# Old ffn rows and the last up columns transposed eight channel tiles at a time, and up's second half begun in two parts

## The chip, the cores and the metric

The kernel runs on one core of a Trainium2 chip. The metric is the device time of one launch in microseconds (us), the median of several runs. The core has five engines that run their own instruction lists and wait for each other through semaphores: PE (TensorE, matmuls and transposes), DVE (VectorE), ACT (ScalarE), POOL (GpSimd) and SP (SyncE, which only issues transfers here). In the profile PEld stands for PE's weight loads. Matmul results go to a memory of eight banks of 128 x 512 floats, called `ps` (or `pf` when it is viewed flat); everything else lies in on-chip tiles of 128 partitions.

## The reference, cut to what matters

One decoder layer works on 512 prompt rows and 64 sample rows (8 sequences of 8), 576 rows in all. After the attention and convolution part it ends with the channel mixer:

```python
def conv_ffn(z, hist, w_up, cw, cb, w_down):
    ext = jnp.concatenate([hist, z @ w_up], 1)
    h = causal_dwconv(ext, cw, cb)          # width 3
    g, v = jnp.split(h, 2, axis=-1)
    return (jax.nn.gelu(g, approximate=True) * v) @ w_down, ext[:, -(FFN_CONV_WIDTH - 1):]
...
    f, ffn_state = conv_ffn(rmsnorm(x, g_ffn_pre), ffn_hist, w_up, ffn_conv_w, ffn_conv_b, w_down)
    x = x + rmsnorm(f, g_ffn_post)
```

`w_up` is 1024 x 5632 and `w_down` 2816 x 1024. For the sample group `hist` is `state_ffn`, two old rows of 5632 for each of 8 sequences, so 16 rows. The last two rows of `ext` are outputs: `ffn_prompt` (2 x 5632) and `ffn_sample` (16 x 5632).

## The kernel before, in words

The order of work on each engine is written out by hand; each engine's block in the program is its queue, and semaphores tie the queues together. A weight tile goes through four hands: SP loads it into `raw` (two slots), ACT rounds it into a high part `wh`, DVE takes the difference as the low part `wl`, and PE multiplies three times (high by high, low by high, high by low, lines 1760 to 1762). PE gives the slot back with `slot_used`.

**Before up.** After the output projection each block of 128 rows is normalised and PE transposes it (`turn_z2`, line 2265); ACT and DVE split the transposed block into the high and low planes of `z2` (`z2_high` line 1221, `z2_low` line 1641). `z2` has two halves of 288 rows. The last block, number 3, belongs to the second half, and is split in two pieces, channel tiles 0 to 3 (piece 5) and channel tiles 4 to 7 (piece 6). DVE counts pieces in `z2_ok`. PE multiplies the first halves of up's first two column tiles, transposes block 3, transposes the 16 old ffn rows (line 2308) and then multiplies the second halves.

The old rows are loaded by POOL in one transfer into `sf`, 16 partitions of 5632 floats (line 841). Each of the 44 channel tiles is one transpose of 16 x 128 into 128 x 16. DVE copies all 44 results to `sfT` at once (line 1682), then clears two columns (`u_pad`), which ACT waits for before it enters the up loop.

**Up.** A loop over 22 steps takes two column tiles a step (gate and value). ACT copies the result to `u`, DVE puts the old rows in front, keeps the last columns in `ulast` (18 a tile: 2 of the prompt, 16 of the samples; lines 1701 and 1703) and convolves, ACT applies gelu, POOL multiplies, DVE writes `hp`.

**Down.** `token_major` multiplies `hp` by `w_down` in two halves of 512 columns, 11 weight tiles a half. After each of the first six weight tiles of the first half it calls `last_rows`, in which PE transposes eight tiles of `ulast` (the sixth time four) into 18 x 128 each, four to a bank of `LBANK`; ACT copies each bank, 18 x 512, to `ustage` (line 1276). When all 11 are copied, POOL stores the rows in two transfers (lines 857 and 858). PE waits for `ul_ev` before its second half uses those banks, and ACT and DVE wait for `ffn_out` before they overwrite `ustage`'s place.

Of the kernel before, what the change touches and what calls it, by code (L numbers as in the profile page):

```python
# [18 lines left out]
F32 = mybir.dt.float32  # L19
# [7 lines left out]
P = 128  # L27
D = 1024
KT = D // P
SEQ = 512  # L30
DB, DT = 8, 8
NS = DB * DT
NT = SEQ + NS
TT = 5
HALF = NT // 2
# [15 lines left out]
FF = 2816  # L51
FT = FF // P
FW = 3
UEXT = 2 + SEQ + DB * (2 + DT)
CEXT = UEXT - 2
# [30 lines left out]
S_UP = S_OUT + KT  # L86
# [116 lines left out]


DBANK = ((0, 1, 4, 5, 6), (2, 3, 7, 0, 1))
LBANK = (2, 3, 7)


def width(n):
# [5 lines left out]
def build_layer(nc, x_prompt, x_sample, cache_kv, state_kv_win, state_conv, state_ffn, page_table,  # L215
# [6 lines left out]
    with ctx:  # L222
        base = (nc.sbuf_base + 63) // 32 * 32

        def at(name, shape, dt, col):
            return nc.alloc_sbuf_tensor_at(name, shape, dt, offset=base + 4 * col)


        A = 0
        B = A + 2 * KT * NT  # L230
        C = B + 6 * 1024
# [59 lines left out]
        msum = at("msum", [P, 2, NT], F32, E + 4 * NT)  # L291

        hb = at("hb", [P, TT, D], F32, FV)
        sf = at("sf", [2 * DB, 2 * FF], F32, C)
        z2 = at("z2", [P, 2, 2, KT, HALF], F32R, A)
        wo1 = at("wo1", [P, 2, 2, 1024], F32R, A)
        wo2 = at("wo2", [P, 2, 2, 1024], F32R, A + 2 * KT * HALF)
# [9 lines left out]
        u = at("u", [P, 2, UEXT], F32, C + 2 * FT * NT)  # L307
        U2 = C + 2 * FT * NT + (2 * UEXT + 7) // 8 * 8
        cv = at("cv", [P, 2, CEXT], F32, U2)
        hs = at("hs", [P, NT], F32, U2 + 2 * CEXT)  # L310
        ulast = at("ulast", [P, 2 * FT, 18], F32, U2 + 2 * CEXT + NT)
        assert U2 + 2 * CEXT + NT + 2 * FT * 18 <= K - TT * D
        fb = at("fb", [P, TT, D], F32, A)
        ustage = at("ustage", [18, 2 * FF], F32, A + 2 * KT * NT - 2 * FF)
# [56 lines left out]
        def pair(q, a=0, b=NT, m=P):  # L371

            return pf[0:m, 1024 * q + LO + a:1024 * q + LO + b]
# [318 lines left out]
        def _(pool):  # L692
# [145 lines left out]
            pool.wait_ge(raw_in[(S_OUT + 7) % 2], raw_value(S_OUT + 7))  # L838
            pool.dma_start(gpost[:, :], g_mix_post[0].partition_broadcast(P)).then_inc(gp_in, 16)
            pool.wait_ge(kv_out, 16 * (4 * 2 + 1 + DB))  # L840
            pool.dma_start(sf[:, :], state_ffn[0].rearrange("b t f -> (b t) f")).then_inc(sf_in, 16)

            with pool.Fori(0, FT) as i:
                pool.wait_ge(h_ok, 2 * i + AHEAD)
# [8 lines left out]
                    ALU.mult).then_inc(h_mul, 1)  # L853
            pool.wait_ge(h_ok, 2 * FT + AHEAD)
            pool.dma_start(gpost2[:, :], g_ffn_post[0].partition_broadcast(P)).then_inc(gp2_in, 16)
            pool.wait_ge(ul_ev, 11)
            pool.dma_start(ffn_prompt[0, 0], ustage[0:2, :]).then_inc(ffn_out, 16)
            pool.dma_start(ffn_sample[0].rearrange("b t f -> (b t) f"), ustage[2:18, :]).then_inc(ffn_out, 16)
            pool.wait_ge(win_out, 16)
            pool.wait_ge(kv_out, 16 * (4 * 2 + 1 + DB))  # L860
            pool.wait_ge(cst_out, 16 * (1 + DB))
            pool.wait_ge(ffn_out, 32)

# [4 lines left out]
        def _(act):  # L868
# [401 lines left out]

            for kc in range(FT // 2):
                hi(S_DOWN + kc + 2)
                for q in range(2 * kc, min(2 * kc + 2, 11)):

                    act.wait_ge(ul_t, q + 1)
                    nc.scalar.copy(ustage[:, q * 512:(q + 1) * 512], ps[0:18, LBANK[q % 3], :]).then_inc(ul_ev, 1)
            act.wait_ge(ffn_out, 32)
            act.wait_ge(gp2_in, 16)

            def root4(i):  # L1280
# [25 lines left out]
        def _(dve):  # L1306
# [379 lines left out]
            with dve.Fori(0, FT) as i:  # L1686
                for j in range(2):
                    b = (S_UP + j) % 2
                    dve.wait_ge(hi_done, 2 * i + (S_UP + j + 3))
                    nc.vector.tensor_tensor(wl[:, b, :], raw[:, b, :], wh[:, b, :].bitcast(F32), ALU.subtract)\  # L1690
                        .then_inc(lo_done, 1)
                    t = i + FT * j
                    hist = u[:, j, 2 + SEQ:UEXT].rearrange("p (b t) -> p b t", t=DT + 2)

                    dve.wait_ge(cv_step, 6 * i + 3 * j + AHEAD)
                    nc.vector.tensor_scalar(hist[:, :, 0:2],
                                            sfT[:, bass.ds(t, 1), :].rearrange("p o (b t) -> p (o b) t", t=2),
                                            1.0, None, ALU.mult).then_inc(u_hist, 1)

                    dve.wait_ge(u_ev[j], 2 * i + 2 + AHEAD)  # L1700
                    nc.vector.tensor_scalar(ulast[:, bass.ds(t, 1), 0:2], u[:, j:j + 1, SEQ:SEQ + 2], 1.0, None,
                                            ALU.mult).then_inc(u_kept, 1)
                    nc.vector.tensor_scalar(
                        ulast[:, bass.ds(t, 1), 2:18].rearrange("p o (b t) -> p (o b) t", t=2),
                        hist[:, :, DT:DT + 2], 1.0, None, ALU.mult).then_inc(u_kept, 1)
# [21 lines left out]
            dve.wait_ge(ffn_out, 32)  # L1727
            def join(half):

                bank = DBANK[half][TT - 1]  # L1730
# [25 lines left out]
        def _(pe):  # L1756
            def three(out, a, b, start, stop):

                (ah, al), (bh, bl) = a, b
                nc.tensor.matmul(out, ah, bh, start=start, stop=False)  # L1760
                nc.tensor.matmul(out, ah, bl, start=False, stop=False)  # L1761
                return nc.tensor.matmul(out, al, bh, start=False, stop=stop)  # L1762
# [435 lines left out]
            def token_major(s0, kn, lhs_ok, taken, tile_done, after):  # L2198
# [19 lines left out]
                for half in range(2):  # L2218
                    for kc in range(kn // 2 - 2 * half):
                        s = s0 + half * (kn // 2) + kc  # L2220
                        pe.wait_ge(lo_done, s + 1)
                        pe.wait_ge(lhs_ok, 4 * kc + 4 + AHEAD)
                        for i in range(TT):
                            if half and kc == 0 and i == 0:
                                pe.wait_ge(ul_ev, 11)
# [76 lines left out]
            tile(0, S_UP % 2, 0, KT, z2, halves=(0,))  # L2302
            pe.wait_ge(z2_ok, 5)
            turn_z2(3)
            pe.wait_ge(sf_in, 16)
# [13 lines left out]

            def last_rows(half, kc):  # L2320

                if half or kc > 5:
# [3 lines left out]
                for q in range(2 * kc, min(2 * kc + 2, 11)):  # L2326
                    if q >= 3:
                        pe.wait_ge(ul_ev, q - 2)
                    for t in range(4):
                        mm = nc.tensor.transpose(ps[0:18, LBANK[q % 3], t * P:(t + 1) * P], ulast[:, 4 * q + t, :],  # L2330
                                                 ident[:, :])
                    mm.then_inc(ul_t, 1)

            pe.wait_ge(u_ev[0], 2 * FT + AHEAD)
            token_major(S_DOWN, FT, h_ok, d_ev, d_tile, last_rows)
# [29 lines left out]
```

## Time and profile before

| | us |
|---|---|
| runs shown | 929.21, 930.14, 930.69 |
| median | 930.14 |
| profiled execution | 929.37 |
| its span in the profile | 927.7 |
| PE busy | 905.4 (98%) |
| PE's share of the chain that ended last | 84% |
| PE transposes of the old ffn rows | 44, from 497.35 on |
| PE transposes of the last up columns | 44, between 781.88 and 818.5 |

Times inside the span are counted from its start. A matmul's duration in the profile is longer than the spacing at which PE starts matmuls, since they are pipelined; what an instruction costs PE is read from the starts.

### The profile page before, as it was taken

The page shows a single profiled execution, that of the slowest core. Times are in us where ns is not written, and L with a number is a line of the kernel's source. Part 1 is how long each engine was busy: PE and PEld are TensorE (multiplying, and loading weights), DVE is VectorE, ACT ScalarE, POOL GpSimd, SP SyncE. Part 2 cuts the span into 40 slices and gives each one's busy share as a digit, 9 for nine tenths or more (in the row PEclk, how much of TensorE's full clock was granted, in tenths as well). Part 3 has the DMA queues.
Part 4 walks back from the last instruction along what each step waited for, and adds up shares of the span by engine and source line. Part 5 has one row for each costly group of instructions (what it writes and reads, how often), then busy time and mean ns, then how long its engine had stood idle before and what let it go on. Part 6 is the DMA issues. An engine that isn't in the chain of part 4 may idle for free.

```text
span 927.7 us, 17627 instructions
## 1 busy us (share of the span) xinstructions
PE 905.4 (98%) x6692; PEld 839.5 (90%) x6692; DVE 568.2 (61%) x1024; ACT 405.3 (44%) x763; POOL 227.1 (24%) x287
## 2 busy tenths in 40 slices
PE   8889999998999999999999999999999999999996
PEld 7889999997888888899889999999999998888885
DVE  6257698998566664578286676676766765123225
ACT  6423263645454545532265455554455544223112
POOL 5863253464433543132000111101111011000000
PEclk9999999999999999999999999999999999999999
DMA  9676543322200001352702322322223223222222
GB/s 270 155 200 210 115 92 85 103 69 70 55 24 1 24 24 47 110 152 76 177 13 70 90 71 87 90 72 86 79 79 90 82 76 102 80 86 91 89 70 102
DMA packets 111760, 85.10 MB, mean 92 GB/s; under 512 B 13586, under 2 KB 98458, under 8 KB 111640
## 3 DMA queue, kind: packets, MB, share of 16 engines
q1 hardware_dynamic: 105317, 66.83, 25.5%
q0 software_dynamic: 4624, 15.19, 6.0%
q10 hardware_dynamic: 1765, 2.32, 0.8%
q8 instruction: 38, 0.62, 0.3%
q14 instruction: 16, 0.13, 0.0%
HBM read 79.24 MB, written 7.18 MB: 93 GB/s over the span
## 4 chain that ended last, share of the span: by engine, by line
PE 84%; DVE 7%; POOL 3%; issue 2%; ACT 1%; DMA 1%; POOLq 0%; DVEq 0%; ACTq 0%
PE ps L1760 23%; PE ps L1762 22%; PE ps L1761 22%; DVE yc L1377 4%; PE ps L2097 2%; PE ps L2070 2%; DVE wl L1310 2%; PE ps L2030 1%; PE ps L2208 1%; PE ps L2210 1%; PE ps L1847 1%; PE ps L2018 1%; PE ps L2091 1%; DMA ptab<-in_page_table_dram 1%; ACT wh L877 1%
## 5 line engine op out<-in xcount | busy, mean ns | idle before, releaser
L1760 PE MATMUL ps<-z,wh 128*128 128x288 f32 x704 | 208.6, 296 | 0.5 <-DVE z L1641 0.5
L1761 PE MATMUL ps<-z,wh 128*128 128x288 f32 x704 | 207.7, 295 | 0.0
L1762 PE MATMUL ps<-z,wl 128*128 128x288 f32 x704 | 207.0, 294 | 0.0
L1310 DVE TENSOR_TENSOR wl<-raw,wh 128x1024 fp32r<-128x1024 f32 x66 | 87.6, 1328 | 155.2 <-ACT wh L877 155.2
L1760 PE MATMUL ps<-zh,wh 128*128 128x288 f32 (+1 forms) x560 | 172.7, 308 | 3.2 <-ACT g L1071 1.8
L877 ACT CAST wh<-raw 128x1024 fp32r<-128x1024 f32 x66 | 68.5, 1039 | 229.1 <-PE ps L1762 125.2
L1762 PE MATMUL ps<-zh,wl 128*128 128x288 f32 (+1 forms) x560 | 165.2, 295 | 0.0
L1761 PE MATMUL ps<-zl,wh 128*128 128x288 f32 (+1 forms) x560 | 165.2, 295 | 0.0
L1762 PEld LDWEIGHTS ps<-z,wl 128*128 128x128 f32 x704 | 132.6, 188 | 0.0
L1760 PEld LDWEIGHTS ps<-z,wh 128*128 128x128 f32 x704 | 131.9, 187 | 0.6 <-issue 0.6
L1761 PEld LDWEIGHTS ps<-z,wh 128*128 128x128 f32 x704 | 132.2, 188 | 0.0
L1377 DVE SCALAR_TENSOR_TENSOR yc<-ext,par,yc 128x512 f32<-128x512 f32 (+1 forms) x180 | 115.0, 706 | 0.0
L1760 PEld LDWEIGHTS ps<-zh,wh 128*128 128x128 f32 (+1 forms) x560 | 104.1, 186 | 6.2 <-ACT g L1071 2.3
L1761 PEld LDWEIGHTS ps<-zl,wh 128*128 128x128 f32 (+1 forms) x560 | 104.3, 186 | 0.5
L1762 PEld LDWEIGHTS ps<-zh,wl 128*128 128x128 f32 (+1 forms) x560 | 104.0, 186 | 0.5
L1262 ACT CAST wh<-raw 128x1024 fp32r<-128x1024 f32 x44 | 46.2, 1049 | 132.4 <-PE ps L1762 132.4
L847 POOL TENSOR_TENSOR hs<-cv 128x512 f32<-128x512 f32 x22 | 28.4, 1290 | 292.0 <-DVE cv L1713 292.0
L1713 DVE SCALAR_TENSOR_TENSOR cv<-u,par,cv 128x592 f32<-128x592 f32 x88 | 73.5, 835 | 12.8 <-DVE cv L1709 0.2
L1690 DVE TENSOR_TENSOR wl<-raw,wh 128x1024 fp32r<-128x1024 f32 x44 | 53.8, 1223 | 32.0 <-ACT wh L1262 32.0
L1084 ACT ACTIVATE probs<-ps,nmax 128x512 f32<-128x512 f32 (+5 forms) x76 | 38.9, 517 | 71.5 <-PE ps L2070 59.2
L795 POOL TENSOR_TENSOR yc<-yc,cprod 128x576 f32<-128x576 f32 x30 | 54.1, 1805 | 65.0 <-ACT cprod L977 62.8
L1760 PE MATMUL ps<-wh,hp 128*128 128x512 f32 x176 | 69.1, 392 | 0.0
(313 smaller groups left out, 1624.7 us busy)
## 6 DMA issues: line engine op xcount, KB each, us to landing
raw<-in_w_up_dram SPq DMA_DIRECT2D x44, 512.0 KB, 3.8
raw<-in_w_in_dram SPq DMA_DIRECT2D x30, 512.0 KB, 4.0
raw<-in_w_down_dram SPq DMA_DIRECT2D x22, 512.0 KB, 3.6
raw<-in_w_out_dram SPq DMA_DIRECT2D x8, 512.0 KB, 3.6
page<-in_cache_kv_dram POOLq DMA_DIRECT2D x16, 192.0 KB, 2.8
x<-in_x_prompt_dram SPq DMA_DIRECT2D x4, 512.0 KB, 6.5
raw<-in_w_in_dram SPq DMA_DIRECT2D x8, 256.0 KB, 3.5
raw<-in_w_attn_out_dram SPq DMA_DIRECT2D x16, 128.0 KB, 3.1
```

What stands on the lines that cost most here:

```text
L795: nc.gpsimd.tensor_tensor(yc[:, CT - 1, :], yc[:, CT - 1, :], cprod[:, l % 3, :], ALU.add)\
L847: nc.gpsimd.tensor_tensor(hs[:, 0:SEQ], cv[:, 0, 0:SEQ], cv[:, 1, 0:SEQ], ALU.mult)\
L877: nc.scalar.copy(wh[:, s % 2, 0:n], raw[:, s % 2, 0:n]).then_inc(hi_done, 1)
L1084: nc.scalar.activation(probs_at[n % 4][:, j * k:(j + 1) * k], ps[:, n % 3, j * k:(j + 1) * k], ACT.Exp, bias=stats(nmax, n)[:, j:j + 1], a ...
L1262: nc.scalar.copy(wh[:, b, :], raw[:, b, :]).then_inc(hi_done, 1)
L1310: nc.vector.tensor_tensor(wl[:, s % 2, 0:n], raw[:, s % 2, 0:n], wh[:, s % 2, 0:n].bitcast(F32), ALU.subtract).then_inc(lo_done, 1)
L1377: nc.vector.scalar_tensor_tensor(dst, src, w, dst, ALU.mult, ALU.add)\
L1690: nc.vector.tensor_tensor(wl[:, b, :], raw[:, b, :], wh[:, b, :].bitcast(F32), ALU.subtract)\
L1713: nc.vector.scalar_tensor_tensor(cv[:, j, :], u[:, j, l:l + CEXT], par[:, bass.ds(t + P_FW + l * 2 * FT, 1)], cv[:, j, :], ALU.mult, ALU.a ...
L1760: nc.tensor.matmul(out, ah, bh, start=start, stop=False)
L1761: nc.tensor.matmul(out, ah, bl, start=False, stop=False)
L1762: return nc.tensor.matmul(out, al, bh, start=False, stop=stop)
```

## The change

`sf` becomes 128 partitions by six groups of 128 floats. Partition 16 j + r of group g holds row r of channel tile 8 g + j, so that one transpose of 128 x 128 turns eight channel tiles; the last group has four tiles (64 partitions). The load becomes six transfers. `ulast` keeps only the 16 sample columns of a tile and a new tile `uends` the two prompt columns, so that eight tiles of `ulast` lie side by side as 128 columns, and all 44 tiles of `uends` as 88. They are turned by six transposes and one, all after the first weight tile of down; ACT copies them in four pieces, and POOL stores them in one transfer for the prompt and six for the samples. PE begins the second half of up's first tile when piece 5 of `z2` is there, and waits for piece 6 only before channel tile 4.

```diff
-LBANK = (2, 3, 7)
+LBANK = (2, 3)
+ROW_GROUPS = [min(8, 2 * FT - 8 * g) for g in range((2 * FT + 7) // 8)]
...
-        sf = at("sf", [2 * DB, 2 * FF], F32, C)
+        sf = at("sf", [P, (2 * FT + 7) // 8, P], F32, C)
...
-        ulast = at("ulast", [P, 2 * FT, 18], F32, U2 + 2 * CEXT + NT)
+        ulast = at("ulast", [P, 2 * FT, 16], F32, U2 + 2 * CEXT + NT)
+        uends = at("uends", [P, 2 * FT, 2], F32, U2 + 2 * CEXT + NT + 2 * FT * 16)
...
-            pool.dma_start(sf[:, :], state_ffn[0].rearrange("b t f -> (b t) f")).then_inc(sf_in, 16)
+            for g in range((2 * FT + 7) // 8):
+                nt = min(8, 2 * FT - 8 * g)
+                v = state_ffn[0].rearrange("b t f -> (b t) f")[:, 8 * g * P:(8 * g + nt) * P]
+                pool.dma_start(sf[0:16 * nt, g, :], v.rearrange("r (j c) -> j r c", c=P)).then_inc(sf_in, 16)
...
-            pool.wait_ge(ul_ev, 11)
-            pool.dma_start(ffn_prompt[0, 0], ustage[0:2, :]).then_inc(ffn_out, 16)
-            pool.dma_start(ffn_sample[0].rearrange("b t f -> (b t) f"), ustage[2:18, :]).then_inc(ffn_out, 16)
+            pool.wait_ge(ul_ev, 4)
+            pool.dma_start(ffn_prompt[0, 0].rearrange("r (j c) -> j r c", c=P), ustage[0:4 * FT, 6, :]).then_inc(ffn_out, 16)
+            for g, nt in enumerate(ROW_GROUPS):
+                v = ffn_sample[0].rearrange("b t f -> (b t) f")[:, 8 * g * P:(8 * g + nt) * P]
+                pool.dma_start(v.rearrange("r (j c) -> j r c", c=P), ustage[0:16 * nt, g, :]).then_inc(ffn_out, 16)
...
-            for t in range(2 * FT):
-                mm = nc.tensor.transpose(pf[:, 2048 + 16 * t:2048 + 16 * (t + 1)], sf[:, t * P:(t + 1) * P],
-                                         ident[0:16, 0:16])
+            for g in range((2 * FT + 7) // 8):
+                m = 16 * min(8, 2 * FT - 8 * g)
+                mm = nc.tensor.transpose(pf[:, 2048 + P * g:2048 + P * g + m], sf[0:m, g, :], ident[0:m, 0:m])
             mm.then_inc(sf_t, 1)
-            pe.wait_ge(z2_ok, 7)
-            tile(0, S_UP % 2, 0, KT, z2, halves=(1,)).then_inc(slot_used, 1)
+            pe.wait_ge(z2_ok, 6)
+            for k in range(KT):
+                if k == KT // 2:
+                    pe.wait_ge(z2_ok, 7)
+                mm = three(pair(0, HALF, NT), (whk[:, S_UP % 2, k, :], wlk[:, S_UP % 2, k, :]),
+                           (z2[:, 1, 0, k, :], z2[:, 1, 1, k, :]), k == 0, k == KT - 1)
+            mm.then_inc(slot_used, 1)
```

The first place is PE's queue between the transposes of block 3 (`hb`) and up's second half. Before:

```order
L2265 MATMUL ps<-ident,hb 128x128 x7
L2308 MATMUL ps<-ident,sf 128x16 [waits o_ev,sf_in]
L2308 MATMUL ps<-ident,sf 128x16 x43
L1760 MATMUL ps<-z_108,wh 128x288 [waits z2_ok]
L1761 MATMUL ps<-z_108,wh 128x288
```

The same place after the change, where line 2280 is `turn_z2` and 1775 to 1777 are the three products:

```order
L2280 MATMUL ps<-ident,hb 128x128 x7
L2324 MATMUL ps<-ident,sf 128x128 [waits o_ev,sf_in]
L2324 MATMUL ps<-ident,sf 128x128 x4
L2324 MATMUL ps<-ident,sf 128x64
L1775 MATMUL ps<-z_108,wh 128x288 [waits z2_ok]
L1776 MATMUL ps<-z_108,wh 128x288
```

Six transposes stand where 44 stood. The wait for `z2_ok` in front of the products is now for six pieces, and a second one, for seven, stands twelve products later.

The second place is ACT's queue in down's first half, where the rounding of weight tiles (`wh`) alternates with the copies to `ustage`. Before, to the third weight tile, and the last copy:

```order
L877 CAST wh<-raw 128x1024 [waits slot_used,raw_in1]
L1276 COPY ustage<-ps 18x512 [waits ul_t] x2
L877 CAST wh<-raw 128x1024 [waits slot_used,raw_in0]
L1276 COPY ustage<-ps 18x512 [waits ul_t] x2
L877 CAST wh<-raw 128x1024 [waits slot_used,raw_in1]
L1276 COPY ustage<-ps 18x512 [waits ul_t] x2
```

After:

```order
L885 CAST wh<-raw 128x1024 [waits slot_used,raw_in1]
L1284 COPY ustage<-ps 128x512 [waits ul_t]
L1287 COPY ustage<-ps 128x128 [waits ul_t]
L1290 COPY ustage<-ps 64x128
L1291 COPY ustage<-ps 88x128
L885 CAST wh<-raw 128x1024 [waits slot_used,raw_in0]
L885 CAST wh<-raw 128x1024 [waits slot_used,raw_in1]
```

All copies now stand behind the first weight tile of this stretch. PE's queue has, after down's first weight tile, these rows in place of the six calls with eight or four transposes each:

```order
L2347 MATMUL ps<-ident,ulast 128x128 [waits u_ev1,u_kept]
L2347 MATMUL ps<-ident,ulast 128x128 x4
L2347 MATMUL ps<-ident,ulast 64x128
L2351 MATMUL ps<-ident,uends 88x128
L1775 MATMUL ps<-wh,hp 128x512 [waits h_ok,lo_done]
```

The next five weight tiles of down follow each other on PE with no transposes between them.

## Rows read from the trace of the kernel before

**Rows 1.** The page, shares of the chain that ended last, by engine

```profile
PE 84%; DVE 7%; POOL 3%; issue 2%; ACT 1%; DMA 1%; POOLq 0%; DVEq 0%; ACTq 0%
```

**Rows 2.** Busy time by stage: length, PE, PEld, DVE, ACT, POOL, PEclk, DMA, GB/s

```profile
520.00:776.00 256.00, 256.00 (x1921) 255.91 (x1920) 172.83 (x341) 131.26 (x181) 31.55 (x40) 1.00 0.28 83
776.00:820.00 44.00, 44.00 (x218) 35.81 (x217) 11.58 (x16) 14.85 (x22) 2.17 (x3) 1.00 0.25 84
```

**Rows 3.** Timeline of PE, 496 to 501: start us, us, engine, line, operation

```profile
496.38 1.03 PE L2265 MATMUL ps<-ident,hb 128*128 128x128 f32 x8
497.35 2.90 PE L2308 MATMUL ps<-ident,sf 16*128 16x16 f32 x44
500.18 0.40 PE L1760 MATMUL ps<-z,wh 128*128 128x288 f32 x1
```

**Rows 4.** Timeline of ACT and DVE, 497 to 505

```profile
497.45 1.07 ACT L1221 CAST z<-ps 128x512 fp32r<-128x512 f32 x2 [2.71 <-PE ps L2265]
498.07 1.29 DVE L1641 TENSOR_TENSOR z<-ps,z 128x512 fp32r<-128x512 f32 x2 [2.01 <-ACT z L1221]
...
501.58 1.28 ACT L1262 ACT_TABLE_LOAD   x1 [3.05 <-DVE u L1685]
503.68 1.05 ACT L1262 CAST wh<-raw 128x1024 fp32r<-128x1024 f32 x1 [0.82 <-PE ps L1762]
```

**Rows 5.** Line 1641 from 497 to 500: duration ns min/median/max, first and last start

```profile
L1641 DVE TENSOR_TENSOR z<-ps,z x2: 680/686/692, 498.1 to 498.7; 128x512 fp32r<-128x512 f32 x2
```

**Rows 6.** Timeline of DVE and PE, 489 to 490, first half of up

```profile
489.35 0.42 DVE L1641 TENSOR_TENSOR z<-ps,z 128x256 fp32r<-128x256 f32 x1 [0.64 <-ACT z L1221]
...
489.92 0.37 PE L1760 MATMUL ps<-z,wh 128*128 128x288 f32 x1 [0.50 <-DVE z L1641]
```

**Rows 7.** Timeline of PE, one matmul of down's 1st, 7th and 10th weight tile

```profile
780.97 0.39 PE L2208 MATMUL ps<-wh,hp 128*128 128x512 f32 x1
...
824.04 0.39 PE L2208 MATMUL ps<-wh,hp 128*128 128x512 f32 x1
...
843.08 0.39 PE L2208 MATMUL ps<-wh,hp 128*128 128x512 f32 x1
```

**Rows 8.** Timeline of PE, eight transposes 128 wide between products, 477 to 479

```profile
477.52 0.39 PE L1762 MATMUL ps<-wo,ml 128*128 128x512 f32 x1
477.76 1.03 PE L2265 MATMUL ps<-ident,hb 128*128 128x128 f32 x8
...
478.86 0.40 PE L1761 MATMUL ps<-wo,mh 128*128 128x512 f32 x1
```

**Rows 9.** Line 2330: duration ns min/median/max, first and last start

```profile
L2330 PE MATMUL ps<-ident,ulast x44: 270/272/273, 781.9 to 818.5; 128*18 128x128 f32 x44
```

**Rows 10.** DMA issues: out<-in, queue, count, KB each, median us to landing

```profile
phi<-in_w_phi_k_dram POOLq DMA_DIRECT2D x4, 256.0 KB, 5.7
...
sf<-in_state_ffn_dram POOLq DMA_DIRECT2D x1, 352.0 KB, 10.4
out_dram<-ustage POOLq DMA_DIRECT2D x1, 352.0 KB, 6.2
```

**Rows 11.** Timeline of POOL, SP and ACT: load of the old rows, ACT in down

```profile
455.36 0.53 POOL L841 DMA_DIRECT2D sf<-in_state_ffn_dram  x1
...
789.38 1.05 ACT L877 CAST wh<-raw 128x1024 fp32r<-128x1024 f32 x1 [5.25 <-PE ps L2210]
...
851.66 0.59 ACT L1291 COPY fb<-ps 64x512 f32<-64x512 f32 x1
```

**Rows 12.** Busy time by stretch around PE's pauses, columns as in rows 2

```profile
386.00:390.00 4.00, 1.95 (x15) 1.75 (x14) 2.84 (x5) 2.31 (x3) 1.46 (x3) 0.97 0.18 36
390.00:394.00 4.00, 4.00 (x21) 4.00 (x21) 0.65 (x1) 0.59 (x1) 1.83 (x4) 0.60 0.96 334
489.00:490.00 1.00, 0.50 (x8) 0.39 (x7) 0.62 (x4) 0.86 (x3) 0.00 (x0) 1.00 0.85 249
496.00:501.00 5.00, 5.00 (x63) 4.80 (x62) 2.06 (x4) 1.07 (x2) 0.00 (x0) 1.00 0.00 0
```

More of the change, by code:

```diff
@@ L205 @@
 DBANK = ((0, 1, 4, 5, 6), (2, 3, 7, 0, 1))
-LBANK = (2, 3, 7)
+LBANK = (2, 3)
+ROW_GROUPS = [min(8, 2 * FT - 8 * g) for g in range((2 * FT + 7) // 8)]
+assert len(ROW_GROUPS) == 6
 def width(n):
@@ L310, in build_layer @@
         hs = at("hs", [P, NT], F32, U2 + 2 * CEXT)
-        ulast = at("ulast", [P, 2 * FT, 18], F32, U2 + 2 * CEXT + NT)
+        ulast = at("ulast", [P, 2 * FT, 16], F32, U2 + 2 * CEXT + NT)
+        uends = at("uends", [P, 2 * FT, 2], F32, U2 + 2 * CEXT + NT + 2 * FT * 16)
         assert U2 + 2 * CEXT + NT + 2 * FT * 18 <= K - TT * D
         fb = at("fb", [P, TT, D], F32, A)
-        ustage = at("ustage", [18, 2 * FF], F32, A + 2 * KT * NT - 2 * FF)
+        ustage = at("ustage", [P, 7, P], F32, A + 2 * KT * NT - 7 * P)
         junk2 = at("junk2", [P, 4, D], F32, A + TT * D)
@@ L861, in _ @@
             pool.wait_ge(cst_out, 16 * (1 + DB))
-            pool.wait_ge(ffn_out, 32)
+            pool.wait_ge(ffn_out, 16 * 7)
         @block.scalar
@@ L1272, in _ @@
                 hi(S_DOWN + kc + 2)
[L1273 to L1277, printed above, removed]
+                if kc == 0:
+                    act.wait_ge(ul_t, 1)
+                    nc.scalar.copy(ustage[:, 0:4, :].rearrange("p g c -> p (g c)"), ps[:, LBANK[0], :])\
+                        .then_inc(ul_ev, 1)
+                    act.wait_ge(ul_t, 2)
+                    nc.scalar.copy(ustage[:, 4, :], ps[:, LBANK[1], 0:P])\
+                        .then_inc(ul_ev, 1)
+                    m = 16 * ROW_GROUPS[5]
+                    nc.scalar.copy(ustage[0:m, 5, :], ps[0:m, LBANK[1], P:2 * P]).then_inc(ul_ev, 1)
+                    nc.scalar.copy(ustage[0:4 * FT, 6, :], ps[0:4 * FT, LBANK[1], 2 * P:3 * P]).then_inc(ul_ev, 1)
+            act.wait_ge(ffn_out, 16 * 7)
             act.wait_ge(gp2_in, 16)
@@ L1700, in _ @@
                     dve.wait_ge(u_ev[j], 2 * i + 2 + AHEAD)
-                    nc.vector.tensor_scalar(ulast[:, bass.ds(t, 1), 0:2], u[:, j:j + 1, SEQ:SEQ + 2], 1.0, None,
+                    nc.vector.tensor_scalar(uends[:, bass.ds(t, 1), :], u[:, j:j + 1, SEQ:SEQ + 2], 1.0, None,
                                             ALU.mult).then_inc(u_kept, 1)
                     nc.vector.tensor_scalar(
-                        ulast[:, bass.ds(t, 1), 2:18].rearrange("p o (b t) -> p (o b) t", t=2),
+                        ulast[:, bass.ds(t, 1), :].rearrange("p o (b t) -> p (o b) t", t=2),
                         hist[:, :, DT:DT + 2], 1.0, None, ALU.mult).then_inc(u_kept, 1)
@@ L1726, in _ @@
             dve.wait_ge(gp2_in, 16)
-            dve.wait_ge(ffn_out, 32)
+            dve.wait_ge(ffn_out, 16 * 7)
             def join(half):
@@ L2224, in token_major @@
                             if half and kc == 0 and i == 0:
-                                pe.wait_ge(ul_ev, 11)
+                                pe.wait_ge(ul_ev, 4)
                             if half and kc == 0 and i >= 3:
@@ L2304, in _ @@
             turn_z2(3)
-            pe.wait_ge(sf_in, 16)
+            pe.wait_ge(sf_in, 16 * ((2 * FT + 7) // 8))
             pe.wait_ge(o_ev, nth_out(3))
-            for t in range(2 * FT):
-                mm = nc.tensor.transpose(pf[:, 2048 + 16 * t:2048 + 16 * (t + 1)], sf[:, t * P:(t + 1) * P],
-                                         ident[0:16, 0:16])
+            for g in range((2 * FT + 7) // 8):
+                m = 16 * min(8, 2 * FT - 8 * g)
+                mm = nc.tensor.transpose(pf[:, 2048 + P * g:2048 + P * g + m], sf[0:m, g, :], ident[0:m, 0:m])
             mm.then_inc(sf_t, 1)
-            pe.wait_ge(z2_ok, 7)
-            tile(0, S_UP % 2, 0, KT, z2, halves=(1,)).then_inc(slot_used, 1)
+            pe.wait_ge(z2_ok, 6)
[5 more added lines that the diff above has]
+            mm.then_inc(slot_used, 1)
             tile(1, (S_UP + 1) % 2, 0, KT, z2, halves=(1,)).then_inc(slot_used, 1)
@@ L2320, in last_rows @@
             def last_rows(half, kc):
-                if half or kc > 5:
+                if half or kc:
                     return
@@ L2325, in last_rows @@
                 pe.wait_ge(u_ev[1], 2 * FT + AHEAD)
[L2326 to L2332, printed above, removed]
+                for g, nt in enumerate(ROW_GROUPS):
+                    mm = nc.tensor.transpose(ps[0:16 * nt, LBANK[g // 4], (g % 4) * P:(g % 4 + 1) * P],
+                                             ulast[:, 8 * g:8 * g + nt, :].rearrange("p t r -> p (t r)"), ident[:, :])
+                    if g == 3:
+                        mm.then_inc(ul_t, 1)
+                nc.tensor.transpose(ps[0:4 * FT, LBANK[1], 2 * P:3 * P], uends[:, :, :].rearrange("p t r -> p (t r)"),
+                                    ident[:, :]).then_inc(ul_t, 1)
             pe.wait_ge(u_ev[0], 2 * FT + AHEAD)
```

## The prediction

> **What bounds the kernel now.** I read the chain that ended last first, to see which engine owns the time: 84% of it is PE [rows 1]. Then the busy times by stage: in the up loop (520 to 776) PE is busy 256.00 of 256.00 us, in down's first half 44.00 of 44.00, while DVE and ACT have a third to two thirds of these stretches free [rows 2]. So in both stages what PE starts, and how far apart, is the time. Last I read PE's timeline at the two places that change. What is to be seen there is the spacing of starts. A transpose of the last columns shows a duration of 272 ns [rows 9], but eight of them take far less than eight times that, because PE overlaps them.
>
> **Place A, entry to up's second half.** Before, the 44 narrow transposes of the old rows run from 497.35 to the first product at 500.18, 2.83 us or 64 ns each [rows 3]. During that time ACT and DVE finish the last block of z2: its first piece starts on DVE at 498.07 and takes 0.69, so it ends at 498.76, and the second ends at 499.36 [rows 4, 5]. Both ends lie before 500.18, so PE waits for nothing there: the 44 transposes set the time, and z2 is hidden behind them.
>
> After, six transposes stand there. At the 0.11 us worked out under place B they end at 497.35 + 0.65 = 498.00. What is late next is z2. PE now waits for piece 5 only, which ends at 498.76. From a DVE end to PE's start the same kind of wait took 489.92 - (489.35 + 0.42) = 0.15 us at the first half [rows 6]. So PE starts the products at 498.91, after a pause of 0.9 us, and place A saves 500.18 - 498.91 = 1.27 us. Twelve products later PE asks for piece 6, ready at 499.36 + 0.15 = 499.51; products of this form start 0.133 us apart (256 us for 1921 of them [rows 2]), so PE is there at about 500.5 and doesn't stop. Without the split the gain would be 500.18 - 499.51 = 0.67; the split is worth 0.6.
>
> Does the rest of the entry follow? ACT's next rounding waited for PE (503.68, released by line 1762), but before it ACT loads a table, 501.58 to 502.86, which waits on DVE's clearing of two columns, and this on the copy of the old rows [rows 4]. That copy now waits only for DVE itself, free at 499.36 instead of after the transposes' end at 500.18, so it moves some 0.8 earlier and the table is there at about 502.0. The rounding is wanted at 503.68 - 1.27 = 502.41. Slack 0.4 us: the whole 1.27 passes on.
>
> **Place B, down's first half.** Before, the starts of one and the same matmul in the 1st and 7th weight tile are 43.07 us apart, six tiles that hold all 44 transposes; from the 7th to the 10th it is 19.04, or 6.35 a tile, with none [rows 7]. The transposes thus cost 43.07 - 6 x 6.347 = 4.99 us of PE, and nothing else ran on PE in that time. After, there are seven, of up to 128 columns instead of 18. The nearest row is a group of eight 128-wide ones between the same kind of products: from the product before at 477.52 to the second after at 478.86 is 1.34; two ordinary spacings of 0.227 (6.347 / 28 products of a tile) take 0.45 of it, so eight cost 0.89, 0.11 each [rows 8]. Seven cost 0.78, and place B saves 4.99 - 0.78 = 4.21 us. Bounds for the seven: 7 x 64 ns = 0.45 from the narrow ones, and 0.97 + 0.1 = 1.07 from the most that a group of eight took (496.38 to 497.35, with a switch back) [rows 3]. So 3.9 to 4.5.
>
> **What lies beside other work.** ACT copies four pieces instead of eleven, all after one rounding; it idled 5.25 us before the next one [rows 11], which covers them. The banks are free sooner than the second half asks. DVE writes the kept columns to two tiles with two instructions as before, in a loop in which it has 83 of 256 us free [rows 2]. Six loads of old rows replace one, on POOL's queue, where the up loop stands behind them. One issue takes 0.53 [rows 11], so five more are 2.7 us, while POOL is busy 12% of the loop and starts it only after 505. The loads must land by 498: 41.7 us after the first issue ends at 455.9. One such load landed in 10.4; loads of 256 KB in short pieces, four issued in a row, landed in 5.7 [rows 10]. I take 5.7, which makes the last land before 470, at no cost; the other end, one after the other at 10.4, is a rival. The seven stores begin once down's first tile is copied, about 785 less 1.3, and must be done when ACT overwrites their place at 851.66 less 5.5 [rows 11]. Even one behind the other at 6.2 [rows 10] they take 43 us and end near 830. The products that take the transposes' place are not delayed: weight tiles 7 to 10 already run at 6.35 with none between them.
>
> **The sum.** 1.27 + 4.21 = 5.5 us. The profiled execution took 929.37, which gives 923.9; it is 0.8 below the median of the runs shown, 930.14, and against that median I predict 924.6.
>
> **A rule weighed.** The Trainium skill (SBUF — State Buffer, "SBUF: two separate sides") says that while DVE runs certain copies through the port that it shares with GpSimd, POOL cannot write the descriptors of its transfers, so that these look stalled. This would speak against thirteen POOL transfers in place of three. In the trace the load's issue beside a DVE subtraction was 0.53 us [rows 11], and no row here shows a transfer held by DVE. It is one more way into the late rows below, with no chance beyond that one's.
>
> **Rivals.**
> *The clock falls in the new pause.* Before, PE ran transposes alone from 496.38 to 500.18 and the granted clock stayed 1.00, that is 2.4 GHz; after a pause of half a microsecond at 489 it stayed 1.00 too. But after 2 us of idle in 386 to 390 the next 4 us had 0.60, a mix of 1.2 and 2.4 GHz [rows 12]. The new pause is 0.9, with 1.6 us of transposes ahead of it: nearer to the half. Price as in that row: 0.40 x 4 = 1.6 us. Time 924.6 + 1.6 = 926.2.
>
> *Only down gains.* If the ACT and DVE chain at the loop's entry does not follow PE, or z2's piece 5 comes later since it is now alone in front, A is lost and B stays: 930.14 - 4.2 = 925.9. The 0.4 us of slack speak against it.
>
> *Wide transposes are not pipelined.* If each took its 0.27 duration [rows 9] plus a wide weight load before it, about 0.4, the seven would cost 2.9 and the six 2.5: B falls to 2.1, A to 0.3, time 927.7. Rows 8 speak against it. Whoever takes the duration as the cost on the old side alone would expect 44 x 0.27 = 12 us off; rows 7 say 5.
>
> *The old rows come late: slower.* PE's wait for the old rows now counts six loads, and behind it stands all of up. Landing one after the other at 10.4 they end at 455.4 + 62.4 = 517.8; with six transposes PE starts at 518.4 instead of 500.18, 18.3 late, less 4.2 later: 944. It decides from the point where the loads end after 503.7, about 8.1 us each in series. For it: the one measured value of this tensor is 10.4. Against it: the four phi loads show that POOL's transfers overlap, and 352 KB at that rate is a fraction of the 41.7 us.
>
> *Nothing to be seen.* Something outside these stages, such as how the shorter programs lie in memory, takes back 4 us. No row speaks for it; the loop is busy throughout.
>
> **How the numbers follow.** Chances: forecast 0.76, clock 0.09, only down 0.06, unpipelined 0.02, late rows 0.04, nothing 0.03. The forecast's own range comes from A between 0.7 and 1.3 and B between 3.9 and 4.5: 924.3 to 925.5. Runs of this kernel lie 0.9 below to 0.6 above their median, and half of that goes on both sides. The clock case and the loss of A add up to 926.2, so I take 923.3 to 926.9. A measurement of this kernel can tell 0.2%, 1.9 us, from no change, so faster means below 928.3: the forecast, the clock, only down, and most of unpipelined, 0.92. Within 0.2% 0.04, slower 0.04.
>
> **What would show it.** Right: the first product after the old rows at about 498.9 with a wait on DVE's z2 in front of it; PE still full in the up loop, which begins 1.3 earlier; the first seven weight tiles of down at 6.35 apart, with one step of 0.8 in the first; the tail unchanged and 5.5 earlier. Wrong: a wait for the load in front of the six transposes, a granted clock below 1.00 between 499 and 505, seven wide transposes that cost over 1.1 us, or a wait for the stores at down's half.

## The result, and the profile after

The change makes the kernel faster, and by more than forecast. In the comparison made for it the changed kernel took 922.81 us (median of 922.20, 922.66, 922.95, 924.17), the kernel before 929.67 (928.32, 929.21, 930.14, 930.69): 6.9 us less, a ratio of 0.9919 with a 95% interval of 0.9898 to 0.9941. The forecast was 924.6, with a range that begins at 923.3, so the time lies 0.5 below the range.

The later comparisons hold more runs. Over all of them the changed kernel has a mean of 923.4 (16 runs, 920.75 to 925.87), the kernel before 929.7 (88 runs): 6.3 us, good to about 0.7 either way by the spread of the runs.

The profiled run took 922.20 with a span of 920.6, 7.1 less than the span before. I read it at the two places first. Place A, timeline of PE, ACT and DVE in the changed kernel, for [rows 3, 4] (start, duration, engine, line, operation, idle before and its releaser):

```profile
494.76 1.03 PE L2280 MATMUL ps<-ident,hb 128*128 128x128 f32 x8
495.63 0.91 PE L2324 MATMUL ps<-ident,sf 128*128 128x128 f32 x6
497.20 0.40 PE L1775 MATMUL ps<-z,wh 128*128 128x288 f32 x1 [0.65 <-DVE z L1656]
...
495.84 1.07 ACT L1229 CAST z<-ps 128x512 fp32r<-128x512 f32 x2 [2.71 <-PE ps L2280]
496.45 1.29 DVE L1656 TENSOR_TENSOR z<-ps,z 128x512 fp32r<-128x512 f32 x2 [2.01 <-ACT z L1229]
497.66 0.88 DVE L1697 COPY sfT<-ps 128x704 f32<-128x704 f32 x1
...
498.93 1.28 ACT L1270 ACT_TABLE_LOAD   x1 [2.02 <-DVE u L1700]
500.69 1.05 ACT L1270 CAST wh<-raw 128x1024 fp32r<-128x1024 f32 x1 [0.48 <-PE ps L1777]
```

The first product comes 497.20 - 494.76 = 2.44 us after block 3's transposes begin; in [rows 3] it was 500.18 - 496.38 = 3.80. That is 1.36 less, and the wait in front of it is on DVE's `z2`, as foreseen. From the first of the six transposes to the product are 1.57 us, where the forecast had 498.91 - 497.35 = 1.56. ACT's rounding at 500.69 still waits for PE, so the gain passes on. Matched by DVE's instructions, the lead over the kernel before grows there from 1.62 (498.07 - 496.45) to 3.00: 1.38.

Place B, timeline of PE in down's first half, for [rows 7]: the same matmul in the first four weight tiles, and the seven transposes.

```profile
777.97 0.39 PE L2223 MATMUL ps<-wh,hp 128*128 128x512 f32 x1
...
778.88 0.82 PE L2347 MATMUL ps<-ident,ulast 128*128 128x128 f32 x6
779.54 0.27 PE L2351 MATMUL ps<-ident,uends 128*88 128x128 f32 x1
...
785.13 0.39 PE L2223 MATMUL ps<-wh,hp 128*128 128x512 f32 x1
...
791.48 0.39 PE L2223 MATMUL ps<-wh,hp 128*128 128x512 f32 x1
...
797.83 0.39 PE L2223 MATMUL ps<-wh,hp 128*128 128x512 f32 x1
```

From the first to the second are 7.16, then 6.35 and 6.35. The seven transposes cost 7.16 - 6.35 = 0.81, where 0.78 was forecast. DVE's lead grows through down from 3.00 to 7.17, by 4.17, and does not change after it.

ACT and POOL at the same place, timeline:

```profile
780.88 0.26 ACT L1291 COPY ustage<-ps 88x128 f32<-88x128 f32 x1
786.29 1.05 ACT L885 CAST wh<-raw 128x1024 fp32r<-128x1024 f32 x1 [5.15 <-PE ps L2225]
...
453.71 3.63 POOL L847 DMA_DIRECT2D sf<-in_state_ffn_dram  x6
...
782.71 3.63 POOL L866 DMA_DIRECT2D out_dram<-ustage  x6
```

The page's DMA issues (count, KB each, median us to landing), for [rows 10]:

```profile
sf<-in_state_ffn_dram POOLq DMA_DIRECT2D x5, 64.0 KB, 5.3
out_dram<-ustage POOLq DMA_DIRECT2D x5, 64.0 KB, 4.1
```

ACT's copies end 5.15 us before its next rounding, and the loads overlap: the last is issued by 457.3 and landed some 6 us later, more than 30 us before PE wants it.

So the two places give 1.38 + 4.17 = 5.55, beside 5.5 in the sum of the forecast. The other 1.62 of DVE's lead was there before either place. It arises at 232 to 237 us, in the attention part. Windows over it, first the kernel before, then the changed one (us; PE, PEld, DVE, ACT, POOL busy with counts; PEclk, DMA, GB/s):

```profile
231.00:237.00 6.00, 4.97 (x30) 4.87 (x30) 1.81 (x8) 2.19 (x8) 3.21 (x4) 0.72 0.45 111
```

```profile
231.00:237.00 6.00, 5.06 (x43) 4.88 (x44) 3.17 (x12) 2.24 (x9) 3.45 (x5) 1.00 0.44 111
```

PEclk, the granted clock, is 0.72 before and 1.00 after, and this behind the same pause. Timeline of PE at its end, before and after:

```profile
232.03 0.40 PE L1760 MATMUL ps<-zh,wh 128*128 128x288 f32 x1 [1.80 <-ACT g L1071]
```

```profile
231.94 0.40 PE L1775 MATMUL ps<-zh,wh 128*128 128x288 f32 x1 [1.80 <-ACT g L1079]
```

Nothing that the change touches is near. So either the clock behaves otherwise from execution to execution, or the change gives more than its instructions somewhere. The experiments are on that.

### The profile page after: what moved, and what is told of

Its sections match the earlier page's. It is cut to its first block, busy times and chain, and to the rows that moved or that the text cites. A ratio compares the mean times of both kernels' runs of the same rounds, so it can differ in the third digit from the quotient of the medians.

```text
span 920.6 us, 17475 instructions
## 1 busy us (share of the span) xinstructions
PE 899.2 (98%) x6617; PEld 834.8 (91%) x6617; DVE 568.5 (62%) x1024; ACT 400.9 (44%) x756; POOL 233.4 (25%) x297
## 4 chain that ended last, share of the span: by engine, by line
PE 84%; DVE 7%; POOL 3%; issue 2%; ACT 1%; DMA 1%; POOLq 0%; DVEq 0%; ACTq 0%
PE ps L1775 23%; PE ps L1777 23%; PE ps L1776 22%; DVE yc L1392 5%; PE ps L2112 2%; PE ps L2085 2%; DVE wl L1325 2%; PE ps L2045 1%; PE ps L2223 1%; PE ps L2225 1%; PE ps L1862 1%; PE ps L2033 1%; PE ps L2106 1%; DMA ptab<-in_page_table_dram 1%; ACT wh L885 1%
```

## The experiments

Theory *instructions*: the gain is 5.5 us at A and B, and all above it is the clock falling or not in some executions of either kernel, by chance. Rival *narrow*: on the old side the 44 narrow transposes at the entry let the clock fall in some executions, so the change gives more than 5.5 on average. Rival *elsewhere*: another part of the change gives the rest. The expectations below call the first *phase*, the second *entry* and the third *kernel* or *elsewhere*. Transposes called unused write to a bank that is free, and nothing reads them.

**Parts of the change, one at a time.** On one chip (before: median 929.64, mean 930.16 over 29 runs). The changed kernel again:

> The changed kernel once more, timed in five rounds beside the kernel before. Two theories. Phase: the change is worth 5.5 us (1.3 at the entry of up, 4.2 in down), and the rest of the 6.9 between the medians is a stretch of 3.4 us at half clock near 232 us, far ahead of the change, which falls in some executions of either kernel and costs 1.7 where it falls. Then the median difference here lies between 4.5 and 6.5, single runs of either kernel lie in groups about 1.7 us apart, and those with the lower mean clock are the longer ones. Kernel: the changed program itself never has that stretch (its layout moves the first stages), so the difference stays at 6.9 +- 0.4 and all runs of the changed kernel lie together.

Measured: 924.22, 6 runs from 920.75 to 925.87, mean 923.75; ratio 0.9938 (0.9914 to 0.9961). The medians differ by 5.4 and the means by 6.4, and the runs do not lie together.

The entry alone (load, six transposes, split wait; down as before):

```diff
-            pool.dma_start(sf[:, :], state_ffn[0].rearrange("b t f -> (b t) f")).then_inc(sf_in, 16)
+            for g in range((2 * FT + 7) // 8):
...
-            for t in range(2 * FT):
+            for g in range((2 * FT + 7) // 8):
```

> Only the entry of up: six loads, six transposes and the split wait; down's transposes, copies and stores as before. Phase: 1.3 us less than before (ratio 0.9986), in the profile the first product after the old rows 0.65 + 0.5 us after the transposes of block 3 begin to end, and down's first six weight tiles still 7.25 apart. Kernel: 1.3 to 3 less, with the early stretch gone in all runs, if the six loads or the smaller program do it.

Measured: 927.94, 11 runs, mean 927.74; ratio 0.9979 (0.9966 to 0.9993). The means differ by 2.4, where the instructions give 1.4; with this spread that is good to about 1 us, and the interval of the ratio holds both.

Down alone (entry as before):

```diff
-        ulast = at("ulast", [P, 2 * FT, 18], F32, U2 + 2 * CEXT + NT)
+        ulast = at("ulast", [P, 2 * FT, 16], F32, U2 + 2 * CEXT + NT)
+        uends = at("uends", [P, 2 * FT, 2], F32, U2 + 2 * CEXT + NT + 2 * FT * 16)
```

> Only down: seven wide transposes, four copies, seven stores; the 44 narrow transposes of the old rows and the single wait stay. Phase: 4.2 us less than before (ratio 0.9955), and 44 narrow transposes in 2.83 us. Kernel: 4.2 to 5.9 less.

Measured: 925.23, 12 runs, mean 925.27; ratio 0.9947 (0.9931 to 0.9962). The means differ by 4.9, where the instructions give 4.2; *narrow* gives nothing here, so an excess of this size is within the noise. Its profile shows what the forecast held for a risk of the new side only. Timeline and window at its entry, where the 44 narrow ones still stand:

```profile
496.10 2.90 PE L2320 MATMUL ps<-ident,sf 16*128 16x16 f32 x44
498.94 0.40 PE L1772 MATMUL ps<-z,wh 128*128 128x288 f32 x1
```

```profile
499.00:503.00 4.00, 4.00 (x22) 4.00 (x22) 0.95 (x2) 1.28 (x1) 0.00 (x0) 0.67 0.01 4
```

A granted clock of 0.67, a mix of 1.2 and 2.4 GHz, with PE busy throughout and 22 products where the changed kernel starts 32 in such a window.

The split wait alone, with the 44 narrow ones kept:

```diff
-            pe.wait_ge(z2_ok, 7)
+            pe.wait_ge(z2_ok, 6)
+            for k in range(KT):
+                if k == KT // 2:
+                    pe.wait_ge(z2_ok, 7)
```

> The kernel before with the split wait alone, and all 44 narrow transposes kept. Since both pieces of z2 end before the narrow transposes do (498.76 and 499.36 against 500.18), the split has nothing to give: same time within 0.3 us (0.9997 to 1.0003 apart from the clock stretch). If it gains 0.5 or more, z2 was not hidden and my account of the entry is wrong.

Measured: 929.59, 11 runs, ratio 1.0000 (0.9985 to 1.0016). Nothing is hidden in the split itself: it pays only once the narrow transposes are gone. This run also tells what the fall at 233 is. Up to 496 us PE has the instructions of the kernel before, and yet the profile lacks that fall:

```profile
231.00:237.00 6.00, 4.85 (x41) 4.67 (x42) 3.35 (x13) 2.19 (x8) 3.24 (x5) 1.00 0.43 111
```

By it this execution gains 1.6 us there on the first profile, while the means of the two kernels are alike (929.91 beside 930.16). So the fall at 233 is not something that the change removes.

The changed kernel with one wait for seven pieces (on another chip):

```diff
-            pe.wait_ge(z2_ok, 6)
-            for k in range(KT):
-                if k == KT // 2:
-                    pe.wait_ge(z2_ok, 7)
...
+            pe.wait_ge(z2_ok, 7)
+            tile(0, S_UP % 2, 0, KT, z2, halves=(1,)).then_inc(slot_used, 1)
```

> The changed kernel with one wait for all seven pieces of z2 in front of up's second half. The first product comes when piece 6 is done, 0.6 us later than with the split; everything behind it is that much later: 0.6 us longer than the changed kernel (ratio to before 0.994 to 0.9955). PE's pause there grows from 0.65 to about 1.25; if the clock falls in it, 1.7 more.

Measured: 924.22, 6 runs from 921.39 to 925.67, mean 923.80, beside 923.75 and 923.41 for the changed kernel in two comparisons of its own: the spread hides 0.6 us. The timeline shows it:

```profile
496.41 0.40 PE L1775 MATMUL ps<-z,wh 128*128 128x288 f32 x1 [1.25 <-DVE z L1656]
```

A pause of 1.25 instead of 0.65: the split is worth 0.60, as forecast.

**The kernel before again**, for the clock at its entry.

> The kernel before against itself: ratio 1.000. Phase: its runs lie in groups 1.7 us apart, and a profile may or may not hold the stretch at half clock near 232. Kernel: every run holds it.

Measured: 929.31, 11 runs from 927.95 to 932.33; ratio 1.0001 (0.9989 to 1.0013). Its profiled run, 932.12, has the fall at the entry that the first profile lacks. Timeline and windows, the last row of the second fence from the first profile, since [rows 12] ends 0.8 us behind the first product; then ACT's next rounding:

```profile
498.60 2.90 PE L2308 MATMUL ps<-ident,sf 16*128 16x16 f32 x44
501.43 0.40 PE L1760 MATMUL ps<-z,wh 128*128 128x288 f32 x1
```

```profile
501.40:506.00 4.60, 4.60 (x25) 4.57 (x25) 0.95 (x2) 1.28 (x1) 0.00 (x0) 0.63 0.01 4
...
501.00:504.00 3.00, 3.00 (x24) 3.00 (x24) 0.24 (x2) 1.60 (x2) 0.00 (x0) 1.00 0.02 5
```

```profile
506.45 1.05 ACT L1262 CAST wh<-raw 128x1024 fp32r<-128x1024 f32 x1 [2.35 <-PE ps L1762]
```

The code is that of the kernel before, so the granted clock at this place is not fixed by the program. The price is to be read too: the first product is 1.25 us later than in the first profile (501.43 beside 500.18), ACT's rounding behind it 2.77 (506.45 beside 503.68 [rows 4]), so the fall costs 1.52.

**The other falls taken away.** To see the entry alone, two long pauses of PE are filled with unused transposes: 14 before the wait for ACT's `g` (the 1.80 us at 232), 16 before the wait for `c_step` at 386 [rows 12]. The changed kernel and the kernel before, both with this edit:

```diff
+                    if k == 0 and x == 8:
+                        for _ in range(14):
+                            nc.tensor.transpose(ps[:, 6, 0:P], ident[:, :], ident[:, :])
...
+            for _ in range(16):
+                nc.tensor.transpose(ps[:, 2, 0:P], ident[:, :], ident[:, :])
             pe.wait_ge(c_step, 2 * CT)
```

> The changed kernel with the same two pauses filled. With the clock taken out of the comparison, the difference to the filled kernel before is the change's own: phase says 5.5 +- 0.4, kernel says 6.5 to 7. It would also be the fastest so far: 920 to 921.5.

> The kernel before with PE's two long pauses filled: 14 unused 128 x 128 transposes ahead of the wait for ACT at 230 us and 16 ahead of the wait for DVE at 386 us (1.80 and 2.05 us of idle; the transposes take 1.5 and 1.7). Phase: if the half-clock stretches at 233 and 390 come from these pauses, both are gone in every run, so the time falls by about 1.7 for the second and 0 to 1.7 for the first: 1.5 to 3.4 less than before, and runs lie closer together. If the pauses are not the cause, the stretches stay and the time is the same or up to 0.3 longer.

Measured: changed with fillers 920.96, 5 runs within 920.52 to 921.54; ratio 0.9917 (0.9905 to 0.9930). It is the fastest kernel of this study, and it beats both. Before with fillers 927.75, ratio 0.9981 (0.9970 to 0.9993), and its 11 runs fall in two groups: 925.77, 926.12, 926.18, 926.56, each with a mean granted clock of 0.999, and seven from 927.22 to 927.98 with 0.994 to 0.997. The profiled run is of the second group, and its only stretch at the lower clock between the start and the last microseconds is behind the 44. Timeline and window:

```profile
493.67 3.03 PE L2313 MATMUL ps<-ident,sf 16*128 16x16 f32 x44
```

```profile
496.60:500.00 3.40, 3.40 (x16) 3.38 (x16) 0.95 (x2) 1.28 (x1) 0.00 (x0) 0.55 0.00 0
```

The filled pauses in the changed kernel, timeline and windows:

```profile
230.33 1.75 PE L2007 MATMUL ps<-ident 128*128 128x128 f32 x14
...
384.80 1.91 PE L2210 MATMUL ps<-ident 128*128 128x128 f32 x16
```

```profile
384.00:390.00 6.00, 5.79 (x47) 5.55 (x46) 3.46 (x6) 2.91 (x4) 2.84 (x6) 1.00 0.41 128
494.00:500.00 6.00, 5.35 (x42) 5.04 (x41) 2.15 (x4) 2.97 (x4) 0.00 (x0) 1.00 0.01 3
```

The groups' means, 926.16 and 927.81, are 1.65 apart: one fall at the entry. That this gap is the fall is read from the one profile and the clocks. From the lower group to the changed kernel with fillers (mean 921.03) are 5.1, near the 5.5 of the instructions; from the mean of all 11 (927.21) are 6.2. So *narrow* is worth 7/11 of 1.65, about 1.05, in these runs.

**Narrow or just late?** To the changed kernel with fillers, transposes are added ahead of the six that delay the products alike: 26 wide ones, or 44 narrow ones.

```diff
+            for _ in range(26):
+                nc.tensor.transpose(pf[:, 2816:2944], ident[:, :], ident[:, :])
```

> The filled changed kernel with 26 unused 128 x 128 transposes ahead of the six, so that PE runs wide transposes alone for 1.0 + 3.4 us. They cover the pause for z2 and then hold PE up by 2.1 us: 921.0 + 2.1 = 923.1. If any transposes in a row let the clock fall: two groups, 923.1 and 924.8. If only narrow ones do: one group.

```diff
+            for _ in range(44):
+                nc.tensor.transpose(pf[:, 2816:2832], sf[0:16, 0, :], ident[0:16, 0:16])
```

> The pair to x_wide: the filled changed kernel with 44 unused narrow transposes (16 x 16, as the old kernel's) ahead of the six, 44 x 64 ns = 2.8 us, the same delay as the 26 wide ones. Theory narrow: the clock falls after narrow transposes and not after wide ones; then two groups, 923.1 and 924.8, and a mean near 924. Theory either (both kinds, or neither, matter; the falls hang on something else in the old entry): one group at 923.1 like x_wide.

Measured: wide 923.24, 5 runs within 922.75 to 923.29, mean 923.07, ratio 0.9929 (0.9916 to 0.9943). Narrow 924.49, 6 runs from 922.66 to 926.38, mean 924.53, ratio 0.9942 (0.9923 to 0.9961). Timeline and window of the wide one, then of the narrow one:

```profile
494.54 3.00 PE L2328 MATMUL ps<-ident 128*128 128x128 f32 x26
...
498.21 0.40 PE L1775 MATMUL ps<-z,wh 128*128 128x288 f32 x1
```

```profile
498.20:501.60 3.40, 3.40 (x26) 3.39 (x26) 0.95 (x2) 1.28 (x1) 0.00 (x0) 1.00 0.00 0
```

```profile
494.38 2.90 PE L2328 MATMUL ps<-ident,sf 16*128 16x16 f32 x44
...
498.11 0.40 PE L1775 MATMUL ps<-z,wh 128*128 128x288 f32 x1
```

```profile
498.20:501.60 3.40, 3.40 (x16) 3.40 (x17) 0.95 (x2) 1.28 (x1) 0.00 (x0) 0.57 0.00 0
```

The products begin at the same time; behind the wide ones the clock is 1.00 and 26 start in the window, behind the narrow ones 0.57 and 16. In these two profiles the fall goes with the narrow ones and not with the delay, and it costs 1.65 (by DVE's instructions the narrow one is 0.25 ahead before it and 1.40 behind after it). It was one profile of each, on two chips. The runs agree in the main: wide gives one group; of the narrow ones one run, 922.66, lies with it, four lie from 924.23 to 924.92 and one at 926.38, where two groups were expected.

**Does the run's length matter?** In the kernel before with fillers, the 44 are done in two lots of 22, the first ahead of the first halves, once with the one wait for `z2` and once with the split wait.

```diff
+            for t in range(FT):
+                mm = nc.tensor.transpose(pf[:, 2048 + 16 * t:2048 + 16 * (t + 1)], sf[:, t * P:(t + 1) * P],
             tile(0, S_UP % 2, 0, KT, z2, halves=(0,))
...
-            for t in range(2 * FT):
+            for t in range(FT, 2 * FT):
```

> The filled kernel before with the 44 narrow transposes in two lots of 22, the first ahead of the products of up's first half, the second where all stood; same instructions on PE. PE then waits 0.74 us for z2, whose chain starts 1.4 later. Theory entry, long run: with only 2.4 us of transposes in a row (block 3 and 22 narrow) no fall; one group at 926.1 + 0.7 = 926.8. If narrow transposes let the clock fall however they stand: two groups, 926.8 and 928.5.

> x_part with the split wait, so that PE's pause for z2 shrinks from 0.53 us to nothing or 0.1. x_part's profile held a stretch at half clock at 499.0, which my theory of one long run of transposes did not expect. If the pause did it: one group at 926.2. If narrow transposes do it however they stand: two groups, 926.2 and 927.9.

Measured: one wait 928.56, 12 runs from 927.13 to 929.22, ratio 0.9989 (0.9978 to 0.9999); split wait 926.73, 10 runs within 926.26 to 927.52, ratio 0.9965 (0.9953 to 0.9978). The means differ by 1.6, or by 2.0 with each beside its own kernel before (two chips); the pause accounts for 0.5. In the profiles the first has the fall, the second does not. Timeline and window of the one, window of the other:

```profile
495.69 1.54 PE L2316 MATMUL ps<-ident,sf 16*128 16x16 f32 x22
497.75 0.40 PE L1760 MATMUL ps<-z,wh 128*128 128x288 f32 x1 [0.53 <-DVE z L1641]
```

```profile
497.00:501.00 4.00, 3.47 (x22) 3.37 (x22) 1.56 (x4) 1.28 (x1) 0.00 (x0) 0.76 0.00 0
```

```profile
497.00:501.00 4.00, 4.00 (x37) 3.97 (x36) 2.06 (x4) 1.65 (x2) 0.00 (x0) 1.00 0.00 0
```

Behind a short lot of narrow transposes with a pause of 0.53 us the clock fell, and without the pause it kept 1.00. So "only a long run of them" does not hold, by one profile of each.

**Fillers with one part each**, to complete the square (edits as above, on another chip than the first two).

> Both pauses filled, the entry of up changed (six loads, six transposes, split wait), down as before. Theory entry: the stretch at half clock is gone in all runs; one group, 926.1 - 1.3 = 924.8, all within 0.8 us, so 2.4 below the filled kernel before on average, of which only 1.3 is the products' earlier start. Theory elsewhere: two groups, 924.8 and 926.5.

> Both pauses filled, down changed, the entry of up as before with its 44 narrow transposes. The filled kernel before ran in two groups, 926.1 (mean clock 0.999) and 927.9 (0.995), and its profile holds a stretch of 3.4 us at half clock that begins at the end of the narrow transposes. Theory entry: the long run of narrow transposes is what lets the clock fall, in some executions. Then this kernel runs in two groups as well, 4.2 lower: 921.9 and 923.6. Theory elsewhere: the stretch belongs to something in down or before; then there is one group.

Measured: with the entry changed 925.47, 6 runs from 924.69 to 927.15, ratio 0.9957 (0.9943 to 0.9971); with down changed 924.31, 6 runs from 922.32 to 925.62, ratio 0.9944 (0.9928 to 0.9960). The means, 925.62 and 924.06, less 921.03 give 4.6 for down and 3.0 for the entry; from the kernel before with fillers, 927.21, they are only 1.6 for the entry and 3.1 for down. So the times do not add up side by side. The spreads are not explained: the entry's was to be one group and spreads over 2.5 us, with its profile at 1.00 over the entry and at the lower clock at 53 us, where PE waits for pages; the lower and upper three of down's are 2.8 us apart on average, more than one fall. The four profiles do add up, matched by DVE's instructions. Against the changed kernel with fillers, the one with down changed loses 1.37 at the entry, the one with the entry changed 4.18 in down, and the kernel before with fillers 2.83 and 4.20; so its fall at the entry costs 1.46. What differs besides lies ahead of 61 us, where the four stand from 0.75 ahead to 0.97 behind.

**The changed kernel a third time:**

> The changed kernel a third time. Medians so far are 922.8 and 924.2. If the change's own worth is 5.5 and 0.6 to 0.9 more from the clock at the entry of up, the mean difference to the kernel before lies between 5.9 and 6.7; without a part from the clock it is 5.5 +- 0.4.

Measured: 923.61, 6 runs from 921.91 to 924.57, mean 923.41; ratio 0.9932 (0.9914 to 0.9950); its mean is 6.5 below that of the runs before beside it.

## Why the prediction was right, and where it was not

**Right by its steps.** Place A: 1.27 forecast, 1.36 to 1.38 measured; the wait on `z2` came, piece 6 did not stop PE, the split was worth 0.60. Place B: 4.21 forecast, 4.17 measured; seven transposes at 0.81. Loads, stores, ACT's copies and the tail cost nothing, and ACT's rounding followed PE, so that *only down gains* did not come. The spacing of starts, not the durations, was the right price for both kinds of transpose. One difference is off and carries nothing: from 455.9 to 498 are 42.1 us, not 41.7.

**The rivals.** No window behind the new pause shows less than 1.00: 0.65 us of pause behind six wide transposes left the clock up in the profiles of the changed kernel, of its two repeats, of the entry alone and of both kernels with fillers and the wide entry, and 1.25 us did without the split. The old rows were never late; the transposes are pipelined. On the weighed rule (the Trainium skill, SBUF — State Buffer, "SBUF: two separate sides"): no run here shows a transfer held; six issues took 3.63 us together.

**The step that failed** is the clock's. The prediction took "before, PE ran transposes alone from 496.38 to 500.18 and the granted clock stayed 1.00" from one execution [rows 12] for a property of the kernel, put the clock at nothing on the old side, and kept it as a danger of the new pause only. It is on the old side that it falls: in the profile of the repeat of the same code 0.63 stood at that place, and behind 44 narrow ones ahead of the products the clock fell in 4 of 7 profiles (the repeat, down alone, fillers alone, narrow added; not in the first, the split alone, nor fillers with down), behind wide ones alone in 0 of 8. Where it falls it is worth 1.65 by the groups of runs and 1.46 to 1.65 between profiles; on average, with the fillers, 1.05. That is a term missing from the sum: 5.5 + 1.05 = 6.6, against 6.3 over all runs. That it makes up all of the 0.8 above the instructions is not shown: the 0.8 is good to 0.7 only, and how often the entry falls without fillers was not measured.

**The reference** failed with it. The forecast was set against 930.14, the median of three runs; in the comparison the kernel before had 929.67, and the 88 runs of all comparisons have a median of 929.52. Of the 1.8 us between 924.6 and 922.81, about 0.5 is this, 0.8 the gain above the instructions that all runs show, and the rest, some 0.5, the luck of four runs.

The Trainium skill (TensorE: Matmul & The Clock Gate, "Part 4: PE-mode transpose") says that transposes do not engage the higher clock. By that the 40 wide ones in a row should be as bad as the narrow ones; they kept 1.00 and one group of times, so here the measurement decides, and it is a matter of which transposes.

**The range** failed besides. It let the runs' spread in by half (by those words the lower end is 923.9; it took 923.3), while one execution of the changed kernel lies up to 2.7 below the mean and 2.4 above. The profiles' 7.1 holds the fall at 233, which the kernel before had in both its profiles and the seven profiles of the changed kernel and of the variants without fillers did not have; they had one at 36 us instead, where PE waits for pages anyway: the changed kernel is 1.7 us behind the first profile after it, and level with it at 61 us. Whether the 6.9 of the first comparison holds it too is not shown. All 16 runs of the changed kernel have a median of 923.6, 1.0 below the forecast, and 0.6 of that is the reference.

**Open.** Why the clock falls behind narrow transposes and not behind wide ones, and why only in a part of the executions. How a lot of 22 does it with a pause behind it. What spreads the runs of the two kernels with fillers and one part, beyond what their profiles show ahead of 61 us. How often the entry falls without fillers: in 2 of 4 profiles with the 44, and its share in the runs is read with fillers only.

## What to carry to other kernels

Price a small transpose by the spacing of starts, and merge many narrow ones into a few wide ones: it took 5.5 us here of instructions alone. A granted clock of 1.00 in one profile is one draw; where a stretch holds little but small transposes, or a pause, look at it in several executions on the old side too, before it is entered as nothing. Where PE must pause for 2 us ahead of dense work, unused wide transposes in the pause are worth a try: here two such fillers took the changed kernel from 923.4 to 921.0, or by 1.9 when each is taken beside its own kernel before.

## What the runs showed of the hardware that was not expected

The same code ran the same place at 1.00 in one execution and at 0.63 in another. 26 unused wide transposes and the six after them kept 2.4 GHz, 44 narrow ones that took as long did not in the profile taken. With the pauses at 232 and 386 filled by 14 and 16 wide ones, none of eight profiles has the lower clock behind either. Without fillers it stood behind the second in eight of nine, which speaks for that filler; behind the first it stood in the two of the kernel before only, so what that filler does is not shown. Five loads of 64 KB on one POOL queue landed in a median of 5.3 us each and a sixth of 32 KB in 6.4, where one of 352 KB to 16 partitions took 10.4 [rows 10].
